# A routed-expert stage: accumulating stores with an index bound, gate and up weights as one operand of 512 columns

## The chip, the cores and the metric

One Trainium2 chip (trn2), one core. The metric is the device time of one execution in microseconds (us), given as the median of several runs; a profiled execution of the same program gives the rows that are read below. Engines are named as the profile names them: PE (matrix products; PEld is its weight load), DVE (vector), ACT (scalar), POOL (GpSimd), SP (the sync engine, which here only issues transfers).

## What is computed

One decoder layer for 1024 prompt rows and 8 sample rows, of 1024 elements each, all in float32: an input projection, a state-space group and a sparse-attention group side by side, an output projection, a LayerNorm, and then a mixture of experts. The change touches only the experts:

```python
scores = sigmoid(h @ router_w)                 # 64 experts, group-limited choice of 6 for each row
slot_tok, slot_w = ...                         # the choices of each expert, padded to blocks of 128 slots
def expert_block(i, acc):
    tok = slot_tok[i]; e = block_e[i]          # a vacant slot names the row behind the last one
    y = (silu(h[tok] @ w_gate[e]) * (h[tok] @ w_up[e])) @ w_down[e]
    return acc.at[tok].add(y * slot_w[i][:, None])
```

`w_gate` and `w_up` are 1024 x 256 for an expert, `w_down` is 256 x 1024. The sum over the blocks, a shared expert's product and the scaled input go through a last LayerNorm.

## The kernel before

The program is a sequence of steps: `project`, `ssd`, `compress`, `attend`, `sample`, `route`, `experts`, `finish`. `route` (L1840 on) writes the rows of the layer to the scratch tensor `x1`, the start of the sum to the scratch tensor `acc`, and a plan: which expert each block of 128 slots belongs to (`k.plan`), and which row each slot holds (`k.toks`). Within an expert's last block the filled slots come first. A vacant slot of partition p holds the row number `NTOK + p` (L2321 to L2325), with `NTOK` = 1032; `x1` and `acc` have 128 rows more than `NTOK`, so these are dump rows that nothing reads. In this execution the plan has 67 blocks.

`experts` runs those blocks in a software pipeline. Each engine has a program of its own and they meet at semaphores; buffers come in twos (`two`, index `u`). For block n:

- SP (`load_gate_up`, L2390; `load_down`, L2396) loads 1 MB of gate weights into `e_gate`, 1 MB of up weights into `e_up` and 1 MB of down weights into `e_down`. The gate and up loads of block n + 2 wait until the gate and up products of block n are done. Each of the 128 partitions gets 8192 contiguous bytes from a load.
- POOL (`gather`, L2419) fetches the 128 rows of a block from `x1` into `e_x` by an indirect transfer, with a bound on the index: rows beyond `NTOK - 1` are not fetched. POOL also adds the weighted result of a block to `acc` by an indirect transfer with an accumulate (`add`, L2423 to L2435), without a bound. The order in its queue is add of block n, then the gather of block n + 4, and so on. An add waits for the landing of the add before it (L2426), since two blocks may hold the same row.
- PE (L2459 on): `turn` transposes the block's rows into `e_pT`; `gate_up` makes the gate product into columns 0 to 255 and the up product into columns 256 to 511 of one PSUM bank, `e_pG`; `turn_hidden` transposes the hidden values; `down` makes the 128 x 1024 result in `e_pY`. The order in one step of the loop is `gate_up(n + 1)`, `turn(n + 2)`, `down(n)`, `turn_hidden(n + 1)`.
- ACT and DVE copy the transposes out of PSUM (`x_half`, `hidden_turned`), make silu and its product with the up half (L2533, L2566), and scale the result by the slots' weights into `e_y` (L2554, L2582). A buffer `e_y` is written again only when the add two blocks earlier has landed (`ysb_free`).

The product loop of a block before the change:

```python
pe.wait_ge(gu_loaded[u], i * 32 + 32)
for w, at in ((wg, 0), (wu, FE)):
    for c in range(DC):
        mm = nc.tensor.matmul(pG[u][:, at:at + FE], xT[u][:, c], w[u][:, c], start=(c == 0), stop=(c == DC - 1))
```

With `DC` = 8 that is 16 products of 256 columns; the trace counts two matrix instructions for each float32 product, so 32. `finish` (L2588 on) starts when all engines have left `experts`, POOL among them, whose last wait is for the landing of the last add (L2457).

Of the kernel before, what the change touches and what calls it, by code (L numbers as in the profile page):

```python
# [25 lines left out]
P = 128  # L26
# [2307 lines left out]
def experts(nc, k, d):  # L2334

    with ExitStack() as ctx:
# [10 lines left out]
        def two(make, name, *a):  # L2347
            return [make(f"{name}{u}", *a) for u in range(2)]


        wg, wu, wd = two(sb, "e_gate", [P, DC, FE]), two(sb, "e_up", [P, DC, FE]), two(sb, "e_down", [P, 2, D])
        xg, xT = two(sb, "e_x", [P, D]), two(sb, "e_xT", [P, DC, P])
        gather_rows, add_rows = two(sb, "gather_rows", [P, 1], I32), two(sb, "add_rows", [P, 1], I32)
        sg, hid, hT = two(sb, "e_silu", [P, FE]), two(sb, "e_h", [P, FE]), two(sb, "e_hT", [P, 2, P])
# [28 lines left out]
        @block.sync  # L2383
        def _(sp):
            nb = number_of_blocks(sp)

            def expert_rows(n):
                return bass.ds(sp.value_load(k.plan[0:1, bass.ds(n, 1)], min_val=0, max_val=NE - 1) * P, P)

            def load_gate_up(n, u):  # L2390
                rows = expert_rows(n)
                sp.wait_ge(gu_done, n + 1)
                sp.dma_start(wg[u][:].rearrange("p c f -> p (c f)"), d["exp_gate"][rows]).then_inc(gu_loaded[u], 16)
                sp.dma_start(wu[u][:].rearrange("p c f -> p (c f)"), d["exp_up"][rows]).then_inc(gu_loaded[u], 16)

            def load_down(n, u):  # L2396
                rows = expert_rows(n)
                sp.wait_ge(down_done, n + 1)
                sp.dma_start(wd[u][:].rearrange("p c f -> p (c f)"), d["exp_down"][rows]).then_inc(down_loaded[u], 16)

            load_gate_up(0, 0)
            load_down(0, 0)
            load_gate_up(1, 1)
            def pair(i, first):
                for u in range(2):
                    n = i * 2 + u
                    with sp.If(nb > n + 2):
                        load_gate_up(n + 2, u)
                    with sp.If(nb > n + 1):
                        load_down(n + 1, 1 - u)  # L2410

            pairs_of_blocks(sp, nb, pair)


        @block.gpsimd
        def _(g):
            nb = number_of_blocks(g)

            def gather(rows, u):  # L2419
                g.indirect_dma_start(xg[u][:], None, d["x1"], bass.IndirectOffsetOnAxis(rows, 0), bounds_check=NTOK - 1,  # L2420
                                     oob_is_err=False).then_inc(gathered[u], 16)

            def add(n, u, first=False):  # L2423

                if not first:
                    g.wait_ge(y_added, n * 16)  # L2426
                    g.sem_inc(ysb_free, 1)
                g.wait_ge(add_staged, n + 1)
                g.nop()
                g.wait_ge(y_act, n + 1)  # L2430
                g.nop()
                g.wait_ge(y_dve, n + 1)
                g.sem_inc(add_begun, 1)
                g.indirect_dma_start(d["acc"], bass.IndirectOffsetOnAxis(add_rows[u][:], 0), ysb[u][:].rearrange("p a b -> p (a b)"),  # L2434
                                     None, compute_op=ALU.add).then_inc(y_added, 16)  # L2435

            def pair(i, first):
                for u in range(2):
                    n = i * 2 + u
                    with g.If(nb > n + 3):  # L2440
                        g.wait_ge(gather_staged, n + 1)
                        g.nop()
                        g.wait_ge(x_turned, n + 4)
                        g.sem_inc(gather_begun, 1)
                        gather(gather_rows[1 - u][:], 1 - u)
                    with g.If(nb > n):
                        add(n, u, first and u == 0)

            for u in range(2):
                g.memset(xg[u][:], 0.0)  # L2450
            g.drain()
            gather(k.toks[:, 0:1], 0)
            gather(k.toks[:, 1:2], 1)
            g.wait_ge(x_turned, 3)
            gather(k.toks[:, 2:3], 0)
            pairs_of_blocks(g, nb, pair)
            g.wait_ge(y_added, nb * 16)  # L2457
            g.nop()

        @block.tensor  # L2460
        def _(pe):
# [12 lines left out]
            def gate_up(n, i, u):  # L2474
                pe.wait_ge(xT_act, n + 1)
                pe.wait_ge(xT_dve, n + 1)
                pe.wait_ge(gu_loaded[u], i * 32 + 32)
                for w, at in ((wg, 0), (wu, FE)):
                    for c in range(DC):
                        mm = nc.tensor.matmul(pG[u][:, at:at + FE], xT[u][:, c], w[u][:, c], start=(c == 0), stop=(c == DC - 1))  # L2480
                mm.then_inc(gu_done, 1)

            def turn_hidden(n, u):
# [235 lines left out]
def more_inputs(a, r):  # L2719
# [7 lines left out]
        "w_out": np.concatenate([a["w_out"][0][0:512], a["w_out"][0][r]]), "ln1_g": a["ln1_g"], "ln1_b": a["ln1_b"],  # L2727
        "router_w": np.concatenate([a["router_w"][0], np.zeros((D, P - NE), np.float32)], 1), "router_bias": a["router_bias"],
        "sh_gate": a["sh_w_gate"][0], "sh_up": a["sh_w_up"][0], "sh_down": a["sh_w_down"][0],
        "exp_gate": a["exp_w_gate"][0].reshape(NE * P, DC * FE), "exp_up": a["exp_w_up"][0].reshape(NE * P, DC * FE),  # L2730
        "exp_down": a["exp_w_down"][0].reshape(NE * P, 2 * D), "ln2_g": a["ln2_g"], "ln2_b": a["ln2_b"],
        "page_table": a["page_table"].reshape(1, NS * NPAGE), "cache_kv_cmp": (a["cache_kv_cmp"][0].reshape(-1, 2, 64, 2, 2, 2, HD // 2)
                         .transpose(0, 5, 2, 6, 3, 1, 4).reshape(-1, KV)),
# [113 lines left out]
```

## Time and profile before

| what | value |
|---|---|
| three runs | 2484.19, 2484.72, 2484.76 us; median 2484.72 us |
| profiled execution | 2485.38 us, of which its span is 2483.7 us |
| PE, PEld, DVE, ACT, POOL busy over the span | 90%, 66%, 32%, 19%, 16% |
| mean granted PE clock over the span | 0.93 of full speed |
| expert stage in the trace | first transpose at 1644.81 us, last add issued at 2422.52 us, next step from 2435.96 us |
| transferred over the span | 439.11 MB in 183740 packets |

The times of rows count from the span's start, and the span is 1.7 us shorter than the profiled execution's own time. The profiled execution is 0.66 us above the median of the runs. A row of instructions gives the engine, the line, the operation and the tiles it writes and reads (written<-read); in a row that groups them, the idle time of the engine before them and what ended it follow. "Landing" is the time from a transfer's issue to the semaphore that says its data is there. q1 is the queue of SP's transfers, q0 that of POOL's.

### The profile page before, as it was taken

The numbers are of one execution on the slowest core, as the hardware profiler recorded it, in microseconds if no ns is written. First come the engines' busy times: TensorE is split into PE (matmuls) and PEld (weight loads), VectorE is DVE, ScalarE is ACT, GpSimd is POOL, SyncE is SP. The second block draws the span as 40 slices with busy tenths as digits, with TensorE's granted clock in tenths as the row PEclk, the third lists the DMA queues.
The fourth block names the chain that finished last, engine by engine and source line by source line (L and its number), as shares of the span: only waits on it lengthen the run. The fifth ranks groups of instructions, "written<-read, shape, count | busy, mean of one in ns | idle before, by whom it ended". The sixth has DMA issues, their size and how long they took to land. (4 is left out here: it accounts for less than half of the span.)

```text
span 2483.7 us, 37660 instructions
## 1 busy us (share of the span) xinstructions
PE 2240.5 (90%) x11523; PEld 1643.2 (66%) x11523; DVE 797.3 (32%) x2239; ACT 461.8 (19%) x1053; POOL 398.9 (16%) x631
## 2 busy tenths in 40 slices
PE   7999998949999599999887998969999999999990
PEld 4676755829999566777653543547777777777760
DVE  3434332640000244445423667611111111111115
ACT  1111112410000045544220110001111111111111
POOL 0000000222222043222100010012222222222212
PEclk9999996957999679999897999989999999999995
DMA  6111102257986610000404210069999999999984
GB/s 243 49 34 49 34 25 106 70 136 232 290 289 211 145 46 6 10 6 5 168 40 142 90 53 18 26 237 347 355 351 361 348 360 357 348 358 349 360 258 162
DMA packets 183740, 439.11 MB, mean 177 GB/s; under 512 B 49836, under 2 KB 119412, under 8 KB 157208
## 3 DMA queue, kind: packets, MB, share of 16 engines
q1 hardware_dynamic: 125616, 326.95, 35.5%
q0 software_dynamic: 26016, 85.16, 13.4%
q10 hardware_dynamic: 32000, 25.70, 3.3%
q8 instruction: 50, 0.82, 0.1%
q14 instruction: 58, 0.48, 0.1%
HBM read 383.02 MB, written 69.78 MB: 182 GB/s over the span
## 5 line engine op out<-in xcount | busy, mean ns | idle before, releaser
L949 PE MATMUL ph<-pages,weight_room 128*128 128x128 f32 (+1 forms) x2176 | 260.0, 284 | 21.9 <-DMA pages<-o_kv_cmp_prompt 21.9
L949 PEld LDWEIGHTS ph<-pages,weight_room 128*128 128x128 f32 x2176 | 258.4, 201 | 23.0 <-issue 22.6
L2480 PE MATMUL e_pG<-e_gate,e_xT 128*128 128x256 f32 x1072 | 244.8, 382 | 1.1 <-ACT e_xT L2520 1.1
L2480 PE MATMUL e_pG<-e_up,e_xT 128*128 128x256 f32 x1072 | 242.3, 379 | 0.0
L2494 PE MATMUL e_pY<-e_down,e_hT 128*128 128x512 f32 x536 | 241.2, 593 | 0.5 <-ACT e_hT L2537 0.5
L2480 PEld LDWEIGHTS e_pG<-e_up,e_xT 128*128 128x128 f32 x1072 | 203.7, 190 | 27.7
L2480 PEld LDWEIGHTS e_pG<-e_gate,e_xT 128*128 128x128 f32 x1072 | 200.5, 192 | 26.5 <-ACT e_xT L2520 1.6
L2434 POOL DMA_INDIRECT s_acc<-e_y,add_rows x67 | 106.4, 1587 | 572.4 <-ACT e_y L2554 566.7
L2566 DVE TENSOR_TENSOR e_h<-e_silu,e_pG 128x256 f32<-128x256 f32 x67 | 28.2, 421 | 436.2 <-ACT e_silu L2533 436.2
L2494 PEld LDWEIGHTS e_pY<-e_down,e_hT 128*128 128x128 f32 x536 | 96.8, 190 | 96.9 <-issue 96.8
L1192 PE MATMUL att_pO<-v_rows,probsT 128*128 128x128 f32 x1056 | 143.9, 281 | 0.0
L292 PEld LDWEIGHTS pX<-weight_room,w_in_sb 128*128 128x128 f32 x1152 | 139.8, 204 | 1.3 <-issue 0.5
L292 PE MATMUL pX<-weight_room,w_in_sb 128*128 128x128 f32 (+1 forms) x1152 | 139.9, 282 | 0.0
L1192 PEld LDWEIGHTS att_pO<-v_rows,probsT 128*128 128x128 f32 x1056 | 133.0, 198 | 0.0
L1963 PE MATMUL r_pO<-weight_room,mixT 128*128 128x512 f32 (+1 forms) x288 | 127.9, 603 | 2.4 <-ACTq L2085 2.4
L1139 POOL TENSOR_TENSOR inv_sum<-row_sum,minus_one 128x1 f32<-128x1 f32 x128 | 70.4, 550 | 259.0 <-ACTq L1326 257.4
L1324 ACT ACTIVATE probs<-probs,neg_max 128x640 f32<-128x640 f32 (+7 forms) x128 | 94.2, 736 | 64.7 <-DVEq L1253 64.6
L2533 ACT ACTIVATE e_silu<-e_pG 128x256 f32<-128x256 f32 x67 | 25.7, 384 | 403.2 <-PE e_pG L2480 403.2
L1963 PEld LDWEIGHTS r_pO<-weight_room,mixT 128*128 128x128 f32 (+1 forms) x288 | 51.8, 182 | 72.3 <-issue 69.2
L906 POOL DMA_DIRECT2D pages<-i_cache_kv_cmp x128 | 70.3, 549 | 178.8 <-issue 129.5
L1179 PEld LDWEIGHTS att_pT<-ident,probs 128*128 128x128 f32 x528 | 57.2, 142 | 55.1 <-issue 51.6
L1179 PE MATMUL att_pT<-ident,probs 128*128 128x128 f32 x528 | 87.7, 290 | 1.7 <-ACT probsT L1333 0.7
(499 smaller groups left out, 2777.5 us busy)
## 6 DMA issues: line engine op xcount, KB each, us to landing
e_gate<-i_exp_gate SPq DMA_DIRECT2D x67, 1024.0 KB, 6.8
e_up<-i_exp_up SPq DMA_DIRECT2D x67, 1024.0 KB, 8.8
e_down<-i_exp_down SPq DMA_DIRECT2D x67, 1024.0 KB, 8.2
pages<-i_cache_kv_cmp ACTq DMA_DIRECT2D x192, 128.0 KB, 6.3
pages<-i_cache_kv_cmp SPq DMA_DIRECT2D x192, 128.0 KB, 5.9
pages<-i_cache_kv_cmp POOLq DMA_DIRECT2D x128, 128.0 KB, 5.4
w_in_sb<-i_w_in SPq DMA_DIRECT2D x3, 2048.0 KB, 12.2
weight_room<-i_x SPq DMA_DIRECT2D x8, 512.0 KB
```

What stands on the lines that cost most here:

```text
L292: mm = nc.tensor.matmul(pX[:, ch // 4, (ch % 4) * P:(ch % 4) * P + R], w[:, c, C_X + ch * P:C_X + (ch + 1) * P], hT[:, c, 0:R], start=(c = ...
L906: eng.dma_start(X[x][:, at:at + KV], d["cache_kv_cmp"][bass.ds(page * PAGE, PAGE)]).then_inc(loaded[x], 16)
L949: mm = nc.tensor.matmul(ph[h][:, kv * P:kv * P + n], w1[:, kv, c], moving(c, kv), start=(c == 0), stop=(c == EC - 1))
L1139: nc.gpsimd.tensor_tensor(inv[:, at:at + 1], L[:, at:at + 1], minus_one[:], ALU.pow)
L1179: mm = nc.tensor.transpose(pT[:, i // 4, (i % 4) * P:(i % 4 + 1) * P], Sm[s % 2][gr][:, i * P:(i + 1) * P], k.ident[:])
L1192: mm = nc.tensor.matmul(pO[gr][:, 0:P], PT[gr][:, i], V[br][:, k0 + i], start=(i == 0), stop=(i == n - 1))
L1324: nc.scalar.activation(Sm[s % 2][gr][:, 0:n], Sm[s % 2][gr][:, 0:n], ACT.Exp, bias=nm[:, at:at + 1], scale=-1.0, accum_out=L[:, at:at + 1])
L1963: mm = nc.tensor.matmul(pO[0:R, n], mT[:, c, 0:R], k.w_out[:, c, n * 512:(n + 1) * 512], start=(c == 0), stop=(c == DC - 1))
L2434: g.indirect_dma_start(d["acc"], bass.IndirectOffsetOnAxis(add_rows[u][:], 0), ysb[u][:].rearrange("p a b -> p (a b)"), None, compute_op=A ...
L2480: mm = nc.tensor.matmul(pG[u][:, at:at + FE], xT[u][:, c], w[u][:, c], start=(c == 0), stop=(c == DC - 1))
L2494: mm = nc.tensor.matmul(pY[u][:, h], hT[u][:, f], wd[u][:, f, h * 512:(h + 1) * 512], start=(f == 0), stop=(f == 1))
L2566: nc.vector.tensor_tensor(hid[u][:], sg[u][:], pG[u][:, FE:2 * FE], ALU.mult).then_inc(h_ready, 1)
```

## The change

Three edits. The two weight buffers become one, `e_gate_up`, with the gate and the up columns of each 128-row chunk side by side, loaded by one transfer of 2 MB (16384 contiguous bytes for a partition) from an input that is laid out so on the host. The 16 products of 256 columns become 8 products of 512 columns into the same PSUM bank. The accumulating store gets the bound that the gather has, so that the vacant slots of a block name no row.

```diff
-        wg, wu, wd = two(sb, "e_gate", [P, DC, FE]), two(sb, "e_up", [P, DC, FE]), two(sb, "e_down", [P, 2, D])
+        wgu, wd = two(sb, "e_gate_up", [P, DC, 2 * FE]), two(sb, "e_down", [P, 2, D])
...
                 sp.wait_ge(gu_done, n + 1)
-                sp.dma_start(wg[u][:].rearrange("p c f -> p (c f)"), d["exp_gate"][rows]).then_inc(gu_loaded[u], 16)
-                sp.dma_start(wu[u][:].rearrange("p c f -> p (c f)"), d["exp_up"][rows]).then_inc(gu_loaded[u], 16)
+                sp.dma_start(wgu[u][:].rearrange("p c f -> p (c f)"), d["exp_gate_up"][rows]).then_inc(gu_loaded[u], 16)
...
                 g.indirect_dma_start(d["acc"], bass.IndirectOffsetOnAxis(add_rows[u][:], 0), ysb[u][:].rearrange("p a b -> p (a b)"),
-                                     None, compute_op=ALU.add).then_inc(y_added, 16)
+                                     None, compute_op=ALU.add, bounds_check=NTOK - 1, oob_is_err=False).then_inc(y_added, 16)
...
-                pe.wait_ge(gu_loaded[u], i * 32 + 32)
-                for w, at in ((wg, 0), (wu, FE)):
-                    for c in range(DC):
-                        mm = nc.tensor.matmul(pG[u][:, at:at + FE], xT[u][:, c], w[u][:, c], start=(c == 0), stop=(c == DC - 1))
+                pe.wait_ge(gu_loaded[u], i * 16 + 16)
+                for c in range(DC):
+                    mm = nc.tensor.matmul(pG[u][:], xT[u][:, c], wgu[u][:, c], start=(c == 0), stop=(c == DC - 1))
```

On PE, in the body of the loop over pairs of blocks (one of its two halves; `ISA` rows are waits), the program before has:

```order
L2477 ISA
L2480 MATMUL e_pG<-e_gate,e_xT 128x256 x8
L2480 MATMUL e_pG<-e_up,e_xT 128x256 x8
L2507 UNCONDITIONAL_BRANCH
L2509 REGISTER_ALU
L2509 COMPARE_AND_BRANCH
L2468 ISA
L2471 MATMUL e_pT<-ident,e_x 128x128 x8
```

and the changed one, whose lines are numbered one or two lower:

```order
L2476 ISA
L2478 MATMUL e_pG<-e_gate_up,e_xT 128x512 x8
L2505 UNCONDITIONAL_BRANCH
L2507 REGISTER_ALU
L2507 COMPARE_AND_BRANCH
L2467 ISA
L2470 MATMUL e_pT<-ident,e_x 128x128 x8
```

The two groups of products became one of the same total width; what comes before and after them stayed.

On SP, at the start of the experts (the loads of block 0, then gate and up of block 1), the program before has:

```order
L2393 DMA e_gate<-i_exp_gate 128x2048
L2394 DMA e_up<-i_exp_up 128x2048
L2388 TENSOR_LOAD block_plan
L2388 ISA x2
L2399 ISA
L2399 DMA e_down<-i_exp_down 128x2048
L2388 TENSOR_LOAD block_plan
L2388 ISA x2
L2393 ISA
L2393 DMA e_gate<-i_exp_gate 128x2048
L2394 DMA e_up<-i_exp_up 128x2048
```

and the changed one:

```order
L2393 DMA e_gate_up<-i_exp_gate_up 128x4096
L2388 TENSOR_LOAD block_plan
L2388 ISA x2
L2398 ISA
L2398 DMA e_down<-i_exp_down 128x2048
L2388 TENSOR_LOAD block_plan
L2388 ISA x2
L2393 ISA
L2393 DMA e_gate_up<-i_exp_gate_up 128x4096
```

Each pair of 1 MB loads became one load of rows twice as long; the down load keeps its place and its size. POOL's program has the same instructions in the same order as before; only the operand of the add's bound is new.

## Rows read from the trace of the kernel before

**Rows 1.** Busy time in one stretch of the expert stage (columns named in its heading).
```profile
core 0: us, PE busy (x) PEld busy (x) DVE busy (x) ACT busy (x) POOL busy (x), PEclk, DMA share, GB/s
1666.00:2412.00 746.00, 746.00 (x3255) 567.14 (x3254) 135.72 (x326) 125.82 (x261) 168.25 (x128) 1.00 1.01 350
```

**Rows 2.** Timeline of PE, two blocks: start, duration, engine, line, operation, tiles, count.
```profile
1818.99 3.62 PE L2480 MATMUL e_pG<-e_gate,e_xT 128*128 128x256 f32 x16
...
1825.90 1.04 PE L2471 MATMUL e_pT<-ident,e_x 128*128 128x128 f32 x8
1826.78 3.60 PE L2494 MATMUL e_pY<-e_down,e_hT 128*128 128x512 f32 x8
1830.21 0.39 PE L2486 MATMUL e_pG<-ident,e_h 128*128 128x128 f32 x2
...
2002.14 3.62 PE L2480 MATMUL e_pG<-e_gate,e_xT 128*128 128x256 f32 x16
...
2009.05 1.04 PE L2471 MATMUL e_pT<-ident,e_x 128*128 128x128 f32 x8
2009.92 3.60 PE L2494 MATMUL e_pY<-e_down,e_hT 128*128 128x512 f32 x8
2013.36 0.39 PE L2486 MATMUL e_pG<-ident,e_h 128*128 128x128 f32 x2
```

**Rows 3.** Transfers in 1700 to 2300 us: a queue's packets, MB, share; issues, landing us.
```profile
q0 software_dynamic: 15212, 47.77, 34.0%
...
e_gate<-i_exp_gate SPq DMA_DIRECT2D x53, 1024.0 KB, 6.8
e_up<-i_exp_up SPq DMA_DIRECT2D x53, 1024.0 KB, 8.8
```

**Rows 4.** Timeline around 2010 us: POOL's issues, and the transposes that need a gather.
```profile
2004.11 1.59 POOL L2434 DMA_INDIRECT s_acc<-e_y,add_rows  x1 [8.52 <-ACT e_y L2554]
2006.00 1.03 POOL L2420 DMA_INDIRECT e_x<-s_x,gather_rows  x1 [0.31 <-issue]
...
2015.55 1.59 POOL L2434 DMA_INDIRECT s_acc<-e_y,add_rows  x1 [8.52 <-ACT e_y L2554]
...
2020.50 1.04 PE L2471 MATMUL e_pT<-ident,e_x 128*128 128x128 f32 x8
```

**Rows 5.** Landings of the gathers (first row) and adds (second), 1665 to 2410 us.
```profile
DMA to landing us min/median/max: 5.9/8.6/11.2
...
DMA to landing us min/median/max: 6.4/8.3/9.6
```

**Rows 6.** Timeline at the start of the experts: first load, first gather, first transposes.
```profile
1633.86 0.36 SPq L2393 DMA_DIRECT2D e_gate<-i_exp_gate  x1
...
1635.61 1.06 POOL L2420 DMA_INDIRECT e_x<-s_x,slot_token  x1 [0.85 <-issue]
...
1644.81 1.97 PE L2471 MATMUL e_pT<-ident,e_x 128*128 128x128 f32 x8 [16.37 <-DMA e_x<-s_x,slot_token]
```

**Rows 7.** Transfers by queue in 1639.5 to 1641.9 us: packets, MB, share.
```profile
q1 hardware_dynamic: 102, 0.70, 70.8%
q0 software_dynamic: 76, 0.29, 29.9%
```

**Rows 8.** The same for 1641.9 to 1645 us, POOL's queue.
```profile
q0 software_dynamic: 127, 0.42, 33.2%
```

**Rows 9.** Transfers in 1650.2 to 1651 us, third gather: GB/s in 40 slices; POOL's queue.
```profile
GB/s 2 3 3 3 411 1 206 1 0 0 1 821 410 1 205 0 0 0 0 0 1 205 0 0 0 0 206 410 1 205 0 0 0 0 1 1 0 0 1 0
...
q0 software_dynamic: 124, 0.02, 14.6%
```

**Rows 10.** Timeline at the end of the experts: the last two adds and what follows.
```profile
2415.29 1.55 POOL L2434 DMA_INDIRECT s_acc<-e_y,add_rows  x1 [8.97 <-ACT e_y L2554]
...
2422.52 1.55 POOL L2434 DMA_INDIRECT s_acc<-e_y,add_rows  x1 [5.68 <-issue]
2435.96 1.28 SPq L2614 DMA_DIRECT2D f_acc<-s_acc  x3
```

**Rows 11.** Issues in 2405 to 2430 us: the last three adds and their median landing.
```profile
s_acc<-e_y,add_rows POOLq DMA_INDIRECT x3, 6.2
```

More of the change, by code:

```diff
@@ L2729, in more_inputs @@
         "sh_gate": a["sh_w_gate"][0], "sh_up": a["sh_w_up"][0], "sh_down": a["sh_w_down"][0],
-        "exp_gate": a["exp_w_gate"][0].reshape(NE * P, DC * FE), "exp_up": a["exp_w_up"][0].reshape(NE * P, DC * FE),
+        "exp_gate_up": np.concatenate([a["exp_w_gate"][0].reshape(NE * P, DC, FE), a["exp_w_up"][0].reshape(NE * P, DC, FE)],
+                                      2).reshape(NE * P, DC * 2 * FE),
         "exp_down": a["exp_w_down"][0].reshape(NE * P, 2 * D), "ln2_g": a["ln2_g"], "ln2_b": a["ln2_b"],
```

## The prediction

> **What bounds the kernel now.** Read the busy times of the expert stage first [rows 1]. From 1666 to 2412 us PE is busy 746.00 us of 746.00, at a granted clock of 1.00, which is 2.4 GHz. The transfer engines look just as full: a share of 1.01, 350 GB/s. Two resources at their limit cannot both set the pace, so look next at who waits. PE's timeline [rows 2] shows one block as a fixed chain without a gap. A block's period is 11.44 us: two adds in a row are issued at 2004.11 and 2015.55 [rows 4]. The landings [rows 3, 5] show that transfers come early. The gather issued at 2006.00 feeds the transposes at 2020.50, 14.50 us later [rows 4], and gathers land 8.6 us after issue, 11.2 at worst [rows 5]. Transfers are busy but ahead; PE sets the pace. So a term counts in full only if it shortens PE's chain in the steady stage, or if it lies at the start, where PE waits for the first gather [rows 6], or at the end, where the last add is awaited [rows 10].
>
> **Part 1: 8 products of 512 columns for 16 of 256.** Take starts, since ends of matrix rows are modelled. From the first gate product to the first transpose there are 32 instructions of 256 columns: 2009.05 - 2002.14 = 6.91 us, and 1825.90 - 1818.99 = 6.91 [rows 2]. The same width in 512 columns is in the trace too: the down products are 8 instructions, 2013.36 - 2009.92 = 3.44 and 1830.21 - 1826.78 = 3.43 us [rows 2]. Sixteen would take 6.87 us. The gain is 0.04 us a block, and 67 blocks (67 times the per-block chain) give **-2.6 us**. Each start is rounded to 0.01 us, so the per-block gain lies between 0.02 and 0.06: -1.3 to -4.0 us. Halving the weight loads adds nothing: PEld is busy 567 of 746 us beside a full PE [rows 1]. SP issues one transfer less for a block and no one waits for its issue, as the loads land 6.8 and 8.8 us after it [rows 3] and are used more than a block later.
>
> **Part 2: one load with rows twice as long.** In the steady stage it is hidden behind PE; the cover is the slack of the gathers, 14.50 - 8.6 = 5.9 us. At the start there is no cover: PE sits idle until the first gather lands (issued 1635.61, first transposes 1644.81 [rows 6]). While that gather and the up load are both in flight, 76 packets of POOL's queue pass beside 102 of SP's [rows 7]: roughly turn about. SP's 0.70 MB there will come in half as many packets, 51. At the same ratio 38 packets of POOL's get through instead of 76, so 38 are left over, 2.4 for each of 16 engines. The stretch shrinks by the time of those 38, half of 29.9% of 2.4 us, 0.36 us. After it the pace is 127 packets in 3.1 us [rows 8], which is 0.39 us for one per engine, so the leftover costs 0.93 us. Net **+0.6 us**. The ends: 0, if the engine that finishes last had passed its up rows already; and 3.0 us, if the gather has to wait out a further 1 MB at the 350 GB/s of [rows 1]. I take +0.6, since it comes from the rows of that very moment.
>
> **Part 3: the bound on the accumulating store.** How much goes? POOL's queue moved 47.77 MB in 1700 to 2300 us [rows 3], in which 52 adds of 128 rows of 4 KB make 27.3 MB. That leaves 20.5 MB for 52 gathers, 96 rows each: a quarter of the slots are vacant. In the steady stage this takes load off transfers that nobody waits for: nothing. Two adds at the end count. The last add waits for the one before it (issued 2415.29, landing some 6.2 us later; the last is issued 2422.52 [rows 10, 11]), and the next step waits for the last. If landing shrank by a quarter, two in a row would give 2 x 1.55 = -3.1 us. But which transfer engines lose rows? The third gather shows it: its queue moved only 0.02 MB, five rows, in 124 packets [rows 9]; the rest are tiny, so a vacant slot remains as a tiny packet. The five rows are the five peaks of 205 and 206 GB/s there (4 KB in a slice of 0.02 us; the higher peaks hold weight packets of 8 KB). They stand one after the other over 0.46 us, though the slices between carry next to nothing. So neighbouring slots share an engine and go one after the other. Vacant slots are the last of a block, so they empty the last engines, and the first ones still carry all their rows. The last adds then land nearly when they did: **-0.2 us** for both. The Trainium skill's page DMA: Bandwidth & Descriptors (Specifications) lists, as a convention, eight partitions for each engine, which agrees with this reading; sharing out evenly would be worth an estimated -3.1 us instead. What the bound costs POOL is unknown. The bounded gather takes 1.03 us, the unbounded add 1.59 [rows 4]. So each add may get shorter or longer by 0.56 us, -1.1 to +1.1 us for the two that count. I take 0, since nothing here separates the bound's cost from the accumulate's.
>
> **Sum.** -2.6 + 0.6 - 0.2 = -2.2 us. Against the profiled execution: 2485.38 - 2.2 = 2483.2. That execution lies 0.66 us above the median of the runs, and against the median the forecast is 2484.72 - 2.2 = **2482.5 us**. That is 0.1%; 0.2%, some 5.0 us, is about what a measurement of this kernel can tell from no change. So the likeliest outcome is "the same", from a real but small gain.
>
> **Rivals.**
>
> *POOL's queue falls behind (slower).* Turn about with packets twice as long, every gather and add could land later by up to 1 MB at 350 GB/s, 3.0 us. For a gather that is 11.2 + 3.0 = 14.2 us at worst, still under 14.50. For an add it is worse: 8.3 + 3.0 = 11.3 us. POOL needs another 1.0 us from a landing to the next add (2415.29 + 6.2 to 2422.52 [rows 10, 11]), so the chain of adds would take 12.3 us a block against a period of 11.44. It would become the slowest loop: 67 x 0.9 = +60 us, 2543 us. It decides where adds land later than 10.4 us. Half a microsecond over that is still 67 x 0.5, +33 us. For it: the full transfer engines [rows 1]. Against it: an add is issued just after the down load, whose packets do not change, and a quarter of its rows are gone. Chance 0.08.
>
> *The start pays in full.* The first gather waits out the longer load: the start costs 3.0 us, not 0.6, and the products gain the 1.3 us of the lower end. 2484.7 - 1.3 + 3.0 - 0.2 = 2486.2 us. For it: 70.8% of the share was SP's while both were in flight [rows 7]. The Trainium skill (DMA: Bandwidth & Descriptors, Queues, rings and completion order) speaks against this change here: an engine drains a whole packet, typically 9 to 17 descriptors, from one ring before it switches, so longer descriptors make POOL's rows wait longer. By that rule the total is near this rival's 2486.2. The counts of [rows 7, 8] do not tell single turns from turns of eight. Chance 0.12.
>
> *The adds shrink as much as their rows (faster).* Both last adds land a quarter earlier, -3.1 us, beside -2.6 of the products and nothing at the start: 2484.7 - 5.7 = 2479.0 us. For it: the bytes do go. Against it: [rows 9]. Chance 0.07.
>
> *The change does less than it says.* Were 512 columns no quicker than twice 256, only the start would be left: 2484.7 + 0.6 - 0.2 = 2485.1 us. The down products [rows 2] speak against it. Chance 0.05.
>
> **How the numbers follow.** My forecast has the remaining 0.68. Its own range adds up the ends of its terms that go together, -4.0 + 0 - 0.2 to -1.3 + 0.6 + 1.1: 2480.5 to 2485.1. The range to hold the time 8 times in 10 takes in the two small cases and a little of the start's and POOL's upper ends: 2480.0 to 2487.5 us. It leaves out the slow POOL queue and most of the faster rival. Faster by over 0.2% is the faster rival, 0.07; slower by over 0.2% is POOL's queue, 0.08; within it, the other three, 0.85.
>
> **What would show it.** In the profile after: 16 instructions of 512 columns for gate and up, 6.87 us from the first of them to the first transpose, and a period near 11.40 us. PE without idle time between 1666 and 2400 us. Gathers landing later than 8.6 us at the median but under 14 us. Transfer share under 1.01 and some 0.14 MB less in each add. First transposes half a microsecond later than 1644.81. The last two adds landing at 6 us again. The forecast is wrong if PE waits for a gather or for `e_y` in the steady stage, if the first transposes come over 2 us later, or if the last adds land over a microsecond sooner.

## The result and the profile after

The changed kernel takes 2488.9 us at the median of 10 runs (2484.20 to 2496.02), the kernel before on the same chip 2484.56 us (2481.39 to 2486.23): ratio 1.002, 95% interval 1.0011 to 1.0029. It is slower by 4.3 us, where the prediction said 2.2 us faster and not to be told from no change. The profiled execution took 2488.75 us, of which 2487.1 us are its span, 3.4 us more than that of before.

Begin with the same stretch of the expert stage (columns as in [rows 1]), in the kernel after:

```profile
1666.00:2412.00 746.00, 743.81 (x2199) 365.06 (x2198) 134.17 (x323) 124.71 (x258) 168.17 (x128) 1.00 0.98 336
```

PE had no idle microsecond in [rows 1]; now it lacks 2.2 of 746. The transfers carry less, 336 GB/s for 350, at a share of 0.98 for 1.01. So the load fell and yet somebody now waits. The gathers' and the adds' tile views, 1665 to 2412 us, say who (who waited: us, times; landing as in [rows 5]):

```profile
who waited for it (us, times):
  ACT e_xT L2518: 39.5, 65
  PEld e_pT L2470: 29.4, 48
...
DMA to landing us min/median/max: 5.8/14.0/15.2
```

```profile
who waited for it (us, times):
  POOL s_acc L2433: 152.7, 17
busy tenths in 40 slices 0000000000000000000000000001111111111110
DMA to landing us min/median/max: 6.0/9.8/11.6
```

Gathers landed after 8.6 us at the median and 11.2 at worst [rows 5]; now it is 14.0 and 15.2, past the 14.50 us after which PE needs them [rows 4]. 48 times a transpose's weight load waits for a gather. The adds land 1.5 us later too, and 17 times the next add waits for the one before it; the gather behind that add in POOL's program then goes out late as well. PE's timeline shows a block without such a wait, and one with it (columns as in [rows 2]; between the two, other rows):

```profile
2004.21 7.03 PE L2478 MATMUL e_pG<-e_gate_up,e_xT 128*128 128x512 f32 x16
2011.08 1.04 PE L2470 MATMUL e_pT<-ident,e_x 128*128 128x128 f32 x8
...
2011.95 3.60 PE L2492 MATMUL e_pY<-e_down,e_hT 128*128 128x512 f32 x8
...
2015.61 7.03 PE L2478 MATMUL e_pG<-e_gate_up,e_xT 128*128 128x512 f32 x16
...
2394.71 7.03 PE L2478 MATMUL e_pG<-e_gate_up,e_xT 128*128 128x512 f32 x16
...
2401.71 0.97 PEld L2470 LDWEIGHTS e_pT<-ident,e_x 128*128 128x128 f32 x8 [0.80 <-DMA e_x<-s_x,gather_rows]
...
2402.71 3.60 PE L2492 MATMUL e_pY<-e_down,e_hT 128*128 128x512 f32 x8
```

From the first product to the first transpose it is 2011.08 - 2004.21 = 6.87 us, as forecast from [rows 2], and one block's period is 2015.61 - 2004.21 = 11.40 us; in the stalled block it is 7.00, and the transposes, too, take longer there: 2402.71 - 2401.71 = 1.00 us to the down products, for 2011.95 - 2011.08 = 0.87. The queues of 1700 to 2300 us, which answer to [rows 3], show that the weight loads land late with them (the down loads, the same in both kernels, landed after 7.9 us before):

```profile
q1 hardware_dynamic: 14965, 163.50, 71.0%
q0 software_dynamic: 14872, 39.27, 27.7%
...
e_gate_up<-i_exp_gate_up SPq DMA_DIRECT2D x52, 2048.0 KB, 10.4
e_down<-i_exp_down SPq DMA_DIRECT2D x52, 1024.0 KB, 9.9
```

POOL's queue moved 39.27 MB, 8.5 less than before. Start and end, which answer to [rows 6] and [rows 10], are nearly as forecast (timelines of the kernel after):

```profile
1632.23 0.36 SPq L2393 DMA_DIRECT2D e_gate_up<-i_exp_gate_up  x1
...
1633.97 1.06 POOL L2419 DMA_INDIRECT e_x<-s_x,slot_token  x1 [0.84 <-issue]
...
1643.70 1.97 PE L2470 MATMUL e_pT<-ident,e_x 128*128 128x128 f32 x8 [16.82 <-DMA e_x<-s_x,slot_token]
...
2418.91 1.55 POOL L2433 DMA_INDIRECT s_acc<-e_y,add_rows  x1 [8.93 <-ACT e_y L2552]
...
2426.02 1.55 POOL L2433 DMA_INDIRECT s_acc<-e_y,add_rows  x1 [5.56 <-issue]
...
2439.33 0.81 SPq L2612 DMA_DIRECT2D f_acc<-s_acc  x2
```

The first transposes start at 1643.70 us, 11.47 after the first load's issue; before it was 1644.81 - 1633.86 = 10.95, so +0.5. From the last add to the next step it is 13.31 us, before 13.44. What lies between them decides: from the first transposes to the last add's issue the kernel before took 2422.52 - 1644.81 = 777.7 us [rows 6, 10], the kernel after 2426.02 - 1643.70 = 782.3 us. That is +4.6 where -2.6 was expected. (The two profiles' spans differ by less than the sum, as the steps ahead of the experts, which the change leaves alone, took 1.6 us less in this execution: 1632.23 against 1633.86.) This stretch is called the **stage** below; it is worked out in the same way from each run's timeline.

### The profile page after: what moved, and what is told of

It is laid out like the page before. It is cut to its first block and busy times, and to the rows that moved or that the text cites. A ratio compares the mean times of both kernels' runs of the same rounds, so it can differ in the third digit from the quotient of the medians.

```text
span 2487.1 us, 35449 instructions
## 1 busy us (share of the span) xinstructions
PE 2239.9 (90%) x10451; PEld 1435.7 (58%) x10451; DVE 797.1 (32%) x2239; ACT 461.9 (19%) x1053; POOL 398.4 (16%) x631
## 3 DMA queue, kind: packets, MB, share of 16 engines
q0 software_dynamic: 26016, 75.41, 11.6%
## 5 line engine op out<-in xcount | busy, mean ns | idle before, releaser
L2478 PE MATMUL e_pG<-e_gate_up,e_xT 128*128 128x512 f32 x1072 | 473.2, 594 | 1.1 <-ACT e_xT L2518 1.1
L2478 PEld LDWEIGHTS e_pG<-e_gate_up,e_xT 128*128 128x128 f32 x1072 | 199.7, 191 | 227.1 <-issue 225.5
L2470 PEld LDWEIGHTS e_pT<-ident,e_x 128*128 128x128 f32 x536 | 68.0, 192 | 58.8 <-DMA e_x<-s_x,gather_rows 29.4
L2470 PE MATMUL e_pT<-ident,e_x 128*128 128x128 f32 x536 | 73.6, 281 | 19.0 <-DMA e_x<-s_x,slot_token 16.8
## 6 DMA issues: line engine op xcount, KB each, us to landing
e_gate_up<-i_exp_gate_up SPq DMA_DIRECT2D x67, 2048.0 KB, 10.3
```

The lines of the kernel that those rows point to most:

```text
L2470: mm = nc.tensor.transpose(pT[:, c // 4, (c % 4) * P:(c % 4 + 1) * P], x8[:, c], k.ident[:])
L2478: mm = nc.tensor.matmul(pG[u][:], xT[u][:, c], wgu[u][:, c], start=(c == 0), stop=(c == DC - 1))
```

## The experiments

Ratios are against the kernel before on the same chip, with 95% intervals. "Gathers" and "adds" are landings in 1665 to 2412 us, minimum/median/maximum.

### One part at a time: the rows' length, the bound, the products

My first theory was that the rows of 16 KB delay POOL's transfers by themselves. Five kernels take the change apart.

**e1_halves**, the load as two transfers of 8 KB rows:

```diff
-                sp.dma_start(wgu[u][:].rearrange("p c f -> p (c f)"), d["exp_gate_up"][rows]).then_inc(gu_loaded[u], 16)
+                for h in range(2):
+                    sp.dma_start(wgu[u][:, h * 4:h * 4 + 4].rearrange("p c f -> p (c f)"),
+                                 d["exp_gate_up"][rows, h * 2048:(h + 1) * 2048]).then_inc(gu_loaded[u], 16)
...
```

> The changed kernel, with its 2 MB load split into two loads of 1 MB, each the half of the 128-row chunks, so that a partition's row is 8 KB again; products of 512 columns and the bound stay. Theory (turns by packet: each packet of POOL's queue waits out one packet of SP's, so 16 KB rows halve POOL's share, adds land later than the next add is ready, gathers land some 14 us after issue and PE waits): gathers land at about 8.6 us at the median again, PE has no idle time in the stage, and the time is that of before less the gain of the products, 2482 us (ratio 0.999). Rival (the bound's tiny packets hold POOL's queue up): gathers stay near 14 us and the time near 2488.

Measured: 2482.69 us, 0.9987 [0.9978, 0.9996]; gathers 5.7/11.9/12.8, adds 5.8/10.1/10.9; stage 775.2 us. The time came as the theory had it; the landing did not: 11.9 us, where the theory gave 8.6 and its rival 14.

**e4_one_load_8k**, one transfer of 2 MB again, but of 8 KB rows, from an input laid out in two halves:

```diff
-                sp.dma_start(wgu[u][:].rearrange("p c f -> p (c f)"), d["exp_gate_up"][rows]).then_inc(gu_loaded[u], 16)
+                sp.dma_start(wgu[u][:].rearrange("p (h c) f -> p h (c f)", h=2),
+                             d["exp_gate_up"][:, rows].rearrange("h r f -> r h f")).then_inc(gu_loaded[u], 16)
...
```

> The changed kernel with its weights still loaded by one 2 MB transfer and one wait, but laid out in two halves, so that a partition's data comes as two rows of 8 KB. It tells the length of a row from the length of a transfer. Theory (turns by packet): as with two loads, gathers near 8.6 us and 2482 us. Rival (an engine finishes its share of the whole transfer, or a good part of it, before it turns to POOL's queue, so the merged transfer itself is what hurts): gathers near 14 us and 2488 us as in the changed kernel.

Measured: 2482.9 us, 0.9989 [0.998, 0.9998]; gathers 4.9/12.3/12.9; stage 775.2. The gathers land as in e1, not as with one load of long rows (14.0). So one transfer or two makes no difference, and the length of a row does.

**e3_no_bound**, the changed kernel without the bound (rows of 16 KB kept):

```diff
-                                     None, compute_op=ALU.add, bounds_check=NTOK - 1, oob_is_err=False).then_inc(y_added, 16)
+                                     None, compute_op=ALU.add).then_inc(y_added, 16)
```

> The changed kernel without the bound: long rows and 512 columns, and every vacant slot is added to its dump row again. Theory: POOL's queue has a third more rows to add at the same halved share, so the adds land later than with the bound (11 us or more), nearly every add waits for the one before it, gathers miss the transposes in more blocks than in the changed kernel, and it is slower than that: 2492 to 2520 us. Rival (the bound is what costs): faster than the changed kernel, 2482 to 2484 us.

Measured: 2482.59 us, 0.9991 [0.9982, 1.0]; stage 774.7. The theory fell here: with long rows and all of the adds' rows nothing waits. The gathers' view of this run has no PE in it:

```profile
who waited for it (us, times):
  ACT e_xT L2518: 32.0, 65
...
DMA to landing us min/median/max: 6.1/8.7/13.6
```

**e2_bound_only**, the kernel before with the bound:

```diff
-                                     None, compute_op=ALU.add).then_inc(y_added, 16)
+                                     None, compute_op=ALU.add, bounds_check=NTOK - 1, oob_is_err=False).then_inc(y_added, 16)
```

> The kernel before with the bound on the accumulating store alone. Theory: POOL's queue has a quarter fewer rows to add and nothing else changes; gathers land at 8.6 us or a little sooner, last adds at 6.0 to 6.2 us as before, time 2484.5 us within 1 us. Rival (the bound holds the queue up): gathers at 10 us or more and 2487 or slower.

Measured: 2485.47 us, 0.9996 [0.9987, 1.0006]: no change in time, yet neither side of the expectation: the gathers are late, and nothing is slower. The landings of gathers (first row) and adds (second) moved against [rows 5]:

```profile
DMA to landing us min/median/max: 4.7/11.9/12.8
...
DMA to landing us min/median/max: 5.8/10.0/10.9
```

The bound takes rows away and makes the gathers land 3.3 us later, the adds 1.7. That stays hidden under 14.5 us. Together with e3 this is the answer to what costs: long rows alone move the median little (8.6 before, 8.7 in e3; the latest gather goes from 11.2 to 13.6), the bound alone to 11.9, both to 14.0, and only with both does PE wait.

How can the stage lose 782.3 - 774.7 = 7.6 us against e3, when PE's row of 1666 to 2412 us lacks 2.2? Ends of matrix rows are modelled, so count from start to start. From the first gate and up product to the transposes it is 6.87 us in every steady block of e3; in the changed kernel it is longer in 19 blocks, up to 7.92 us, and the sum over all blocks is 4.4 us above e3's. Each of the 19 starts its transposes 0.04 us after its gather's landing. From the transposes to the down products it is 0.88 us in e3 and up to 1.00 in the changed kernel, 3.1 us more in sum. PE's other steps agree within 0.1 us. So 7.5 of the 7.6 us lie where PE needs the gathered rows.

**e5_256_cols**, the changed kernel with the products back in two groups:

```diff
-                for c in range(DC):
-                    mm = nc.tensor.matmul(pG[u][:], xT[u][:, c], wgu[u][:, c], start=(c == 0), stop=(c == DC - 1))
+                for at in (0, FE):
+                    for c in range(DC):
+                        mm = nc.tensor.matmul(pG[u][:, at:at + FE], xT[u][:, c], wgu[u][:, c, at:at + FE], start=(c == 0), stop=(c == DC - 1))
```

> The changed kernel with its 8 products of 512 columns put back to 16 of 256 on the same merged operand. Long rows and bound stay. It prices the products by themselves and the stall beside them. PE's chain is 0.04 us a block longer, which also gives the transfers 0.04 us a block more: gathers 13 to 14 us, a little less waiting than in the changed kernel, and a time of 2488 to 2491 us. If the products gained nothing, it would equal the changed kernel, 2488.9 us, with the same waiting; if PE's waits vanish at the longer period, it is at 2485 us.

Measured: 2492.05 us, 1.0029 [1.0018, 1.0039]; gathers 5.0/14.0/15.4; stage 785.8. That is above the 2488 to 2491 us expected. Its stage is 3.5 us above the changed kernel's, of which the products of 67 blocks, 0.04 us longer in each, make 2.7, so the products of 512 columns gain something like the forecast even beside the stalls; without stalls e1, e3 and e4 put the stage 2.5, 3.0 and 2.5 us below that of before.

### What about the bound: uneven engines, the check, or the missing rows

The next theory was that vacant slots, the last of a block, leave some transfer engines with less to do than others. Three kernels deal the slots out so that of any eight neighbouring partitions a like number is vacant: partition p holds slot `(p % 8) * 16 + p // 8`.

```diff
-                    nc.vector.tensor_scalar(at_slot[t % 2][0:R, c], io128[0:R], slotf[0:R, t, c:c + 1], None, ALU.is_equal)
+                    nc.vector.tensor_scalar(at_slot[t % 2][0:R, c], io_slot[0:R], slotf[0:R, t, c:c + 1], None, ALU.is_equal)
...
```

**e8_spread** does so in the changed kernel, **e9_spread_halves** in e1, **e10_spread_bound_only** in e2.

> The changed kernel, with the slots of a block dealt out to the partitions so that vacant slots no longer lie on the last partitions alone: partition p holds slot (p mod 8) * 16 + p / 8, so each group of eight neighbouring partitions has the same number of rows, give or take one. Bound and long rows stay. After the first runs: neither the bound alone (gathers land 11.9 us after issue, hidden) nor the long rows alone (8.7 us) make PE wait; together they do (14.0 us at the median, 15.2 at most, against 14.5 that are free). Theory (uneven engines): the bound empties only the transfer engines of the last partitions; these run ahead into the next weights, while the others keep every row of the add and then take turns with weight rows that are there already. Dealt out evenly, every engine is rid of a quarter of the adds and gathers: gathers land under 10 us, adds under 8.3 us, PE never waits, the last two adds land up to 0.6 us sooner each, time 2480.5 to 2482.5 us. Rival (the bound itself, its tiny packets or its checking, slows POOL's queue): gathers near 14 us and 2488 us as in the changed kernel.

> The same dealing out of the slots, with the weights in two loads of 8 KB rows. Theory: gathers land sooner than with one load of long rows, both hidden, so the time is that of the run above within 1 us, 2480.5 to 2482.5 us. Rival: gathers at 11.9 us as with the bound and short rows, time 2482.7 us.

> The kernel before (products of 256 columns, two loads) with the bound and the dealt-out slots. Theory: gathers fall from the 11.9 us of the bound alone to under 8.6 us, the value before; the time stays that of before, less what the last two adds gain, 2483 to 2485 us. Rival: gathers stay at 11.9 us.

Measured: e8 2491.89 us, 1.0026 [1.0015, 1.0037], gathers 6.0/14.2/15.0; e9 2483.01 us, 0.9989 [0.998, 0.9998], 5.8/11.9/12.9; e10 2484.9 us, 1.0001 [0.9992, 1.001], 4.9/12.0/13.4. Each lands as its twin without the dealing, against the theory. But this does not clear uneven engines, since the dealing did not even them out. Four neighbouring partitions share an engine, and the next four go to another. The packet records of the third gather before [rows 9] show it: four of its five rows start 0.155 us apart, at 1650.327, .482, .638 and .793 us, each as the one before ends (a row takes 0.159 us); the fifth starts at 1650.732, beside the third, so on another engine. The dealing gives slots 0 to 63 to one four of every eight partitions and slots 64 to 127 to the other, so the vacant slots stay together. In e8's add issued at 1741.59 us, of a block with 65 vacant slots, their tiny packets come in eight runs of about eight, as in the changed kernel's add of the same block (1739.28 us): eight engines have no row there, and the others nearly all of theirs. Dealt evenly, they would come by fours. So the runs show that the delay is there also with other engines emptied; whether it comes from some engines having fewer rows than others was not tried by any run.

**e11_bound_drops_none** keeps the bound but sets it so high that no row is left out:

```diff
-                                     None, compute_op=ALU.add, bounds_check=NTOK - 1, oob_is_err=False).then_inc(y_added, 16)
+                                     None, compute_op=ALU.add, bounds_check=NTOK + P - 1, oob_is_err=False).then_inc(y_added, 16)
```

> The changed kernel with its bound raised by 128, so that no index lies outside it: the adds carry all 128 rows again, the bound is still there. If the gathers are late because rows are missing from the adds, this is the kernel without a bound again: gathers land near 8.7 us at the median, PE has no gap in the steady stage, about 2482.6 us. If the bound itself is the cause (a store that is checked is handled in another way), gathers land near 14.0 us, PE waits, about 2489 us. Adds near 8.2 us in the first case, 9.8 in the second.

Measured: 2482.2 us, 0.9985 [0.9976, 0.9994]; gathers 6.4/9.4/13.2, adds 6.6/8.2/9.2; stage 774.7. The check costs nothing that shows; the missing rows do it.

**e14_drop_upper** and **e15_drop_lower** ask which missing rows. Both set the bound to `NTOK + P // 2 - 1`; e15 also counts the vacant slots' row numbers down from the last dump row:

```diff
-            nc.vector.tensor_scalar(ip[:], ip[:], float(NTOK + 1), None, ALU.add)
+            nc.vector.tensor_scalar(ip[:], ip[:], -1.0, float(NTOK + P), ALU.mult, ALU.add)
```

> The changed kernel with its bound raised by 64, so that only vacant slots of partitions 64 to 127 are dropped: some 2240 of the 2380 vacant slots, but the four blocks with under 64 rows still carry 64. If the missing rows of every block keep the gathers late, little changes: gathers land 13.5 to 14.5 us at the median, PE waits, 2487 to 2489 us. If the nearly empty blocks have to set it off, gathers land near 9 us and the time is about 2482.5 us.

> The changed kernel with the same raised bound, the vacant slots' row numbers counted down instead of up, so that only vacant slots of partitions 0 to 63 are dropped: some 140 of 2380, in the four blocks with under 64 rows. If the missing rows of every block keep the gathers late, this is nearly the kernel without a bound: 8.7 to 9.5 us at the median, perhaps a few late ones right behind those blocks, about 2482.5 us. If nearly empty blocks set off a state that keeps itself up, gathers land at 13 to 14 us over long stretches behind them, and the time is 2486 to 2489 us.

Measured: e14 2492.34 us, 1.0031 [1.002, 1.0041], stage 783.7, above the 2487 to 2489 us expected; e15 2481.79 us, 0.9986 [0.9977, 0.9995], stage 775.8. The gathers' views, e14 and then e15:

```profile
  PEld e_pT L2470: 30.8, 48
...
DMA to landing us min/median/max: 9.7/14.1/15.5
```

```profile
  PEld e_pT L2470: 0.2, 1
...
DMA to landing us min/median/max: 6.4/9.3/13.7
```

The holes of the four emptiest blocks alone do not start it; the missing rows of every block keep it up. The changed kernel's own trace agrees. Its third block has 5 rows. The gathers issued behind that add, the three next and the fifth (transfers in short windows from 1694, 1705, 1717, 1728 and 1751 us) land later and later; the one left out, at 1739 us, took 12.4:

```profile
e_x<-s_x,gather_rows POOLq DMA_INDIRECT x1, 5.8
...
e_x<-s_x,gather_rows POOLq DMA_INDIRECT x1, 9.5
...
e_x<-s_x,gather_rows POOLq DMA_INDIRECT x1, 11.6
...
e_x<-s_x,gather_rows POOLq DMA_INDIRECT x1, 13.7
...
e_x<-s_x,gather_rows POOLq DMA_INDIRECT x1, 14.5
```

A delay builds up over some six blocks and then stays, with dips to 11 us; the other block of 5 rows, at 2236 us, sets it back in the same way, to 8.1 us.

### Where the delay sits

Look at what the engines pass 5 to 7 us after an add's issue. First the kernel before (add issued at 2015.55 [rows 4], transfers by queue in 2020.55 to 2022.55 us: packets, MB, share), then the changed one (add at 2052.41, 2057.41 to 2059.41 us), e2 (add at 2050.68) and e3 (add at 2013.04). A row counts whole where it starts, so a share can pass 100%:

```profile
q0 software_dynamic: 136, 0.49, 105.6%
q1 hardware_dynamic: 2, 0.00, 0.1%
```

```profile
q0 software_dynamic: 111, 0.32, 73.1%
q1 hardware_dynamic: 23, 0.19, 32.0%
```

```profile
q0 software_dynamic: 115, 0.34, 77.6%
q1 hardware_dynamic: 27, 0.20, 31.6%
```

```profile
q0 software_dynamic: 132, 0.48, 102.7%
q1 hardware_dynamic: 2, 0.02, 2.6%
```

With all rows in the adds, the 16 engines pass POOL's rows as one block between two weight loads. With rows missing, weight rows run in between. Counted from the packet records over all adds issued from 1700 to 2300 us, the weight rows that start in these 2 us are 3 on average in the kernel before, in e3 and in e11, but 22 in e2 and 21 in the changed kernel.

Two prices follow, both counted from the packet records of 1700 to 2300 us. A POOL row that meets weight rows waits out one each time: the most frequent distance between the starts of gather rows is then 0.46 us beside 8 KB rows and 0.77 us beside 16 KB rows, which is one weight row (0.31, 0.61 us) and one gather row (0.16 us). That is why row length matters only in this pattern. The Trainium skill (DMA: Bandwidth & Descriptors, Queues, rings and completion order), weighed in the prediction, has an engine drain a packet of typically 9 to 17 descriptors before it switches; the spacings here are turns of one row, and the measurement decides. Second, a 16 KB row that starts while six or more add rows are in flight takes 907 ns on average in the changed kernel, for 623 ns with none; 638 of 6653 rows do so there, 94 of 6766 in e11. The adds' rows cost each engine 116 us there for 152 in e11, but the weight rows 425 for 406: half of the engine time that the bound frees is lost again. Why missing rows let the weights slip in between, when fewer rows should be done sooner, was not settled. Uneven engines, as the theory of e8 had them, are one candidate left open. A delay that lengthens the very overlap which causes it fits the slow build-up, but no run shows that step by itself.

### Shorter rows, earlier gathers, and a faster version

**e6_quarters**, the load as four transfers of 4 KB rows, bound kept:

```diff
+                for h in range(4):
+                    sp.dma_start(wgu[u][:, h * 2:h * 2 + 2].rearrange("p c f -> p (c f)"),
+                                 d["exp_gate_up"][rows, h * 1024:(h + 1) * 1024]).then_inc(gu_loaded[u], 16)
...
```

> The changed kernel with the 2 MB load as four loads of 512 KB, rows of 4 KB; bound kept. If the queues take turns by one row, a gather's row waits out one weight row, so landings go with the row length: 14.0 us with 16 KB, 11.9 to 12.3 with 8 KB, some 10.5 to 11 us with 4 KB. PE full, about 2482.6 us, and the first transposes no later than with halves (10.5 us after the first load). If row length matters only above 8 KB, gathers stay at 12 us, with the same time. Slower than 2485 if four issues of a load cost SP or the engines more than the rows give back.

Measured: 2492.59 us, 1.0028 [1.0018, 1.0037]; gathers 6.9/10.8/12.1; stage 780.2. The landing went with the row length as expected, 14.0, 12, 10.8; the time did not. Now the weights are late (all waits of 1650 to 2410 us, e6):

```profile
PEld e_pG L2480 <- DMA e_gate_up<-i_exp_gate_up: 4.5, 7, 1.2
PE e_pG L2480 <- DMA e_gate_up<-i_exp_gate_up: 3.1, 5, 1.0
```

With the bound kept, 16 KB rows make the gathers late, four loads of 4 KB rows the weights, 8 KB rows neither. Whether the weights are late by their short rows or by the four issues is not separated: SP's four issues span 1.89 us, the two of e1 0.85.

**e13_gather_early**, each gather ahead of the add that it followed:

```diff
-                    with g.If(nb > n + 3):
+                    with g.If(nb > n + 4):
                         g.wait_ge(gather_staged, n + 1)
                         g.nop()
-                        g.wait_ge(x_turned, n + 4)
+                        g.wait_ge(x_turned, n + 5)
                         g.sem_inc(gather_begun, 1)
-                        gather(gather_rows[1 - u][:], 1 - u)
+                        gather(gather_rows[u][:], u)
...
```

> The changed kernel (16 KB rows, bound kept) with each gather placed ahead of the add that it now follows, as its buffer is free right after the transposes. It is issued some 5 to 6 us earlier, so its slack grows from 14.5 to some 20 us. If PE's waits for gathers are all that the change lost, they go, though gathers may still take 14 to 16 us: about 2482.6 us. If the loss lies elsewhere, about 2489 us remain. If the gather's rows ahead of the add's make the adds land later than 10.4 us, the adds' own chain sets the pace: slower than 2489 us, PE waiting for e_y's buffer.

Measured: 2488.57 us, 1.0008 [0.9999, 1.0017]; gathers 8.2/13.9/15.9, adds 5.9/10.5/12.0; stage 783.0. It tells little of what it was made for, since the gathers did not come earlier (timeline of e13):

```profile
2021.35 0.14 DVE L2579 COPY gather_rows<-slot_token 128x1 int32 x1
...
2025.81 1.59 POOL L2433 DMA_INDIRECT s_acc<-e_y,add_rows  x1 [8.49 <-DVE e_y L2582]
2027.70 1.03 POOL L2419 DMA_INDIRECT e_x<-s_x,gather_rows  x1 [0.30 <-issue]
...
2043.20 1.17 PE L2472 MATMUL e_pT<-ident,e_x 128*128 128x128 f32 x8
```

The gather's row numbers are ready at 2021.35, but POOL's program is held by an add that waits for the one before, and the gather goes out at 2027.70. It is used at 2043.20, so the slack is 15.5 us where it was 14.4. The adds' own chain, a landing of 10.5 us and the 1.0 us from there to the next add, is 11.5 us, as long as a block. So whether PE's waits for gathers are all of the changed kernel's loss was not tried by this run; the count from start to start above answers it. The same count splits this run's 8.3 us over e3: 5.7 lie in PE's late or longer transposes, and 2.7 at the end, where the last add but one is issued 4.0 us after the last down product's start, 1.3 in the changed kernel.

**e12_gather_first**, e1 with the first weight load behind the first gather's issue; **e16_no_bound_halves_gather_first**, the same without the bound:

```diff
+            sp.wait_ge(first_gather, 1)
             load_gate_up(0, 0)
...
             gather(k.toks[:, 0:1], 0)
+            g.sem_inc(first_gather, 1)
```

> The kernel with the load in two halves (2482.7 us), and the first weight load held back until POOL has issued the first gather. If weight rows ahead of that gather's rows are what the start waits for, the gather lands some 4 us after its issue where it took about 8.8, the weights come 2.8 us later and then set the first products: they start some 3.5 us earlier, about 2479.2 us. If the gather is slow by itself, it lands after 8 us again and the delayed weights come on top: 2482.7 to 2485.5 us.

> The products of 512 columns, the load in two halves of 8 KB rows, the first weight load behind the first gather's issue, and no bound on the add. Products -2.5 us against the kernel before, the start another -0.5 to -1.5 us as in the run with the bound: 2481 to 2482 us, ratio near 0.9983. Gathers land at 8.5 to 9 us, as without a bound. If the bound helped the start or the end, it is 2482.6 us or more.

Measured: e12 2481.23 us, 0.9982 [0.9973, 0.9991]; e16 2482.34 us, 0.9987 [0.9978, 0.9996], gathers 6.5/9.3/11.4; each misses its expected time, e12 between its two cases, e16 a little above the 2481 to 2482. The first transposes start 8.3 us after the first gather's issue in e12, 8.8 in e1: half a microsecond where some 4 were expected. The weight load went out at 1638.86 us, while the gather was still being issued (1638.27 to 1639.33), so their rows still met, and what the gather takes without them stays open. The gain cannot be told from e1's time.

Eight runs (e1, e3, e4, e9, e11, e12, e15, e16) lie at 0.9982 to 0.9991 of the kernel before, with intervals that overlap, so they can't be ranked. The simplest is the change without its bound, e3; or with it, if the rows stay at 8 KB, e1 or e4. Each is faster than the changed kernel (1.002). Against the kernel before the gain is 0.1 to 0.2%, and e3's interval reaches 1.0.

## Why the prediction was wrong

- **Part 1, the products: right.** Forecast -2.6 us; 6.87 us from first product to first transpose; e1, e3 and e4 gain 2.5 to 3.0 us in the stage, e5 loses 3.5 us to the changed kernel there.
- **The start: right.** Forecast +0.6, measured +0.5 in the first transposes' delay. That is one execution each; the profiled executions of six kernels with 8 KB rows (before, e1, e2, e4, e9, e10) take 10.3 to 11.1 us, of eight with 16 KB rows (after, e3, e5, e8, e11, e13, e14, e15) 10.9 to 11.5, and the means differ by 0.5 us as well.
- **The last two adds: right.** The last add is issued 7.1 us after the one before, as before (7.2), and the next step follows 13.31 us after it (13.44). The reading of [rows 9] behind this is right only in part: four neighbouring slots share an engine and go one after the other, and the fifth row overlaps the third and fourth on another engine. What sharing out evenly would be worth, -3.1 us by the prediction, no run shows, as e8 did not share out evenly.
- **The step that failed** is in Part 3, "In the steady stage this takes load off transfers that nobody waits for: nothing", together with Part 2's cover, "the slack of the gathers, 14.50 - 8.6 = 5.9 us". The bound takes 8.5 MB off POOL's queue in 600 us and makes the gathers land 3.3 us later (e2); with that, long rows cost another 2.1 us (8 KB against 16 KB rows: 11.9 in e1, 14.0). The two together use up 5.4 of the 5.9 us at the median, and the latest gathers stall PE: 19 blocks' transposes start late. Against e3's stage that is 782.3 - 774.7 = 7.6 us, 7.5 of them at the transposes. So the term was +7.6 where it was put at 0. The cover itself was read correctly; its price was added up edit by edit, and neither edit by itself makes PE wait (e2, e3).
- **The rival that POOL's queue falls behind** named the queue and the direction, but neither the cause nor the path. It laid the delay to long rows and counted the missing rows against it; it had the gathers still in time, at 14.2 us at worst (measured 15.2), and the loss in the adds' chain. Adds landed later than its 10.4 us in part of the blocks only (median 9.8, maximum 11.6), and PE lost its time at the transposes that wait for gathers. The kernel became slower by 4.3 us, not 60.
- **The other three rivals** did not come. The start cost half a microsecond, not 3.0; the last two adds landed after 6.0 and 6.2 us, before after 6.2 and 6.0; and 512 columns were quicker.
- **"Gathers under 14 us"** was the right thing to watch: the profile after shows 14.0 at the median, and PE waiting for them, which the prediction gave as the sign that it is wrong.

## What to carry to other kernels

A slack read from the landings of one kernel holds for that kernel's mix of transfers; where two edits both touch the mix, price them together, or run each alone before trusting the sum. Fewer bytes in a queue need not mean earlier landings: look at which queue's packets pass side by side in the few microseconds that matter, not at the load over the stage. And where two queues met here, the length of a row in one decided how long the other's rows waited, so try it on both sides.

## What the runs showed that was not expected

- Leaving a quarter of the rows out of the accumulating transfers delayed their neighbours here: gathers from 8.6 to 11.9 us (e2), while a bound that leaves none out does not (9.4, e11).
- The delay builds up over blocks: gathers behind a block of 5 rows land after 5.8 us, those of the next blocks after 9.5, 11.6 and 13.7 us.
- A 16 KB weight row takes 907 ns beside six or more add rows, 623 ns beside none (changed kernel).
- Four neighbouring partitions of an indirect transfer share an engine: four rows of a gather of five go one after the other, 0.155 us apart, the fifth beside them.
- With the weight loads as four of 4 KB rows the gathers come forward (10.8 us) and the weights are late instead (e6).
